# Three transposes per step of a mixer stage: from TensorE to SBUF-to-SBUF DMAs

### Which function is being tuned?

```python
h = layer_norm(x) * (1.0 + scale1) + shift1
proj = h @ w_in[l]
qa, ka, va, ra, lra, qb, kb, vb, gates = jnp.split(proj, SPLIT_POINTS, axis=-1)
...
o_a = gla_chunked(qa, ka, va, log_a)
y_a = (rms_norm(o_a, gla_norm_g[l]) * jax.nn.silu(ra...)).reshape(B, S, D)
...
y_b = swa_with_sinks(qb, kb, vb, swa_sinks[l]).reshape(B, S, D)
g_a, g_b = jnp.split(gates, N_BRANCH, axis=-1)
y = jax.nn.sigmoid(g_a) * y_a + jax.nn.sigmoid(g_b) * y_b
x = layer_norm_affine(ALPHA * x + gate1 * (y @ w_o[l]), ln1_g[l], ln1_b[l])
h2 = layer_norm(x) * (1.0 + scale2) + shift2
u = h2 @ w_up[l]
...
x = layer_norm_affine(ALPHA * x + gate2 * (f @ w_down[l]), ln2_g[l], ln2_b[l])
```

### What was edited?

Three of the five kinds of TensorE transposes in a step become transposing DMAs that SyncE issues, each of 128x1024 bf16, 256 KB, from SBUF to SBUF: the sliding attention's rotated queries (`turn_q`), the normed x of the next tile (`turn_x`), and the linear attention's queries and keys in one (`turn_qk`; they now lie in one tile `qk`, and the two halves of `kqT` have changed places). Their TensorE units, their banks and ScalarE's copies are gone. The modulation of x, before split between ScalarE and VectorE on its way out of PSUM, is done by VectorE alone, in place in SBUF, eight operations of 128x128. ScalarE's copy of y additionally waits for the query transpose of the next tile. The loop on SyncE now runs over all 33 steps: store of tile s-2, the three transposes, load of tile s+2. Tile 0 of x is still transposed by TensorE, and so are the sliding attention's keys, the probabilities and y.

```diff
-PE_STEP = [("kqT", "t", 0), ("lra", "s", 0), ("sc", "t", 0), ("wo", "w", 0), ("kv", "s", 0), ("A", "t", 0), ("wo", "w", 1), ("U", "t", 0), ("sc", "t", 1),
+PE_STEP = [("lra", "s", 0), ("sc", "t", 0), ("wo", "w", 0), ("kv", "s", 0), ("A", "t", 0), ("wo", "w", 1), ("U", "t", 0), ("sc", "t", 1),
            ("v", "s", 0), ("z", "s", 0), ("v", "s", 1), ("sc", "t", 2), ("o", "t", 0), ("qb", "s", 0), ("qb", "s", 1), ("pt", "t", 0), ("D", "s", 0),
            ("sc", "t", 3), ("q", "s", 0), ("k", "s", 0), ("pv", "t", 0), ("r", "s", 0), ("pt", "t", 1), ("r", "s", 1), ("pv", "t", 1), ("swaT", "s", 0),
-           ("ga", "s", 0), ("ga", "s", 1), ("xT", "n", 0), ("gb", "s", 0), ("gb", "s", 1), ("y", "t", 0)]
-ACT_STEP = [("kqT", "t", 0), ("lra", "s", 0), ("sc", "t", 0), ("kv", "s", 0), ("v", "s", 0), ("sc", "t", 1), ("z", "s", 0), ("v", "s", 1), ("ln1", "w", 0),
+           ("ga", "s", 0), ("ga", "s", 1), ("gb", "s", 0), ("gb", "s", 1), ("y", "t", 0)]
+ACT_STEP = [("lra", "s", 0), ("sc", "t", 0), ("kv", "s", 0), ("v", "s", 0), ("sc", "t", 1), ("z", "s", 0), ("v", "s", 1), ("ln1", "w", 0),
             ("sc", "t", 2), ("qb", "s", 0), ("qb", "s", 1), ("o", "t", 0), ("D", "s", 0), ("sc", "t", 3), ("ln", "n", 0), ("r", "s", 0), ("r", "s", 1),
-            ("swaT", "s", 0), ("ga", "s", 0), ("ga", "s", 1), ("xT", "n", 0), ("gb", "s", 0), ("gb", "s", 1), ("y", "t", 0)]
+            ("swaT", "s", 0), ("ga", "s", 0), ("ga", "s", 1), ("gb", "s", 0), ("gb", "s", 1), ("y", "t", 0)]
 DVE_STEP = [("sc", "t", 0), ("wo", "w", 0), ("kv", "s", 0), ("A", "t", 0), ("wo", "w", 1), ("sc", "t", 1), ("U", "t", 0), ("ln1", "w", 0), ("sc", "t", 2),
             ("z", "s", 0), ("ln", "n", 0), ("qb", "s", 0), ("pt", "t", 0), ("qb", "s", 1), ("D", "s", 0), ("sc", "t", 3), ("o", "t", 0), ("q", "s", 0),
             ("k", "s", 0), ("pv", "t", 0), ("pt", "t", 1), ("pv", "t", 1), ("xT", "n", 0), ("ga", "s", 1)]
...
-        qm = r2.put("qm", [128, 512], BF16)
-        km = r2.put("km", [128, 512], BF16)
+        qk = r2.put("qk", [128, 2, 512], BF16)
+        qm, km = qk[:, 0, :], qk[:, 1, :]
...
+            def turn_q(s):
+
+                sy.wait_ge(g_qtm.sem, g_qtm.of(s))
+                sy.wait_ge(a_qtm.sem, a_qtm.of(s, 1))
+                if s:
+                    sy.wait_ge(p_mix.sem, p_mix.of("sc", s - 1, 3))
+                sy.dma_start_transpose(out=qT[:, :, :], in_=qtm[:, :, :].rearrange("p a d -> p (a d)")).then_inc(d_qT.sem, d_qT.landed(s))
+
+            def turn_x(n):
+
+                sy.wait_ge(a_xn.sem, a_xn.of(n))
+                if n >= 2:
+                    sy.wait_ge(p_mix.sem, p_mix.of("gb", n - 2, 1))
+                else:
+                    sy.wait_ge(p_pre.sem, p_pre.of("G", NG - 1, 7))
+                sy.dma_start_transpose(out=hTs[n % 2][:, :, :], in_=xn[:, :]).then_inc(d_xT.sem, d_xT.landed(n))
+
+            def turn_qk(t):
+
+                sy.wait_ge(v_km.sem, v_km.of(t))
+                if t:
+                    sy.wait_ge(p_mix.sem, p_mix.of("o", t - 1, 1))
+                sy.dma_start_transpose(out=kqT[:, :, :], in_=qk[:, :, :].rearrange("p a b -> p (a b)")).then_inc(d_kq.sem, d_kq.landed(t))
+
+            for s in range(NSUB):
                 if s == LAST:
                     sy.wait_ge(d_cast_up.sem, d_cast_up.of(7))
                     load_up(0, 3)
-                store_x1(s - 2)
-                if s + 2 < NSUB:
+                if s >= 2:
+                    store_x1(s - 2)
+                turn_q(s)
+                if s + 1 < NSUB:
+                    turn_x(s + 1)
+                turn_qk(s)
+                if s >= 2 and s + 2 < NSUB:
                     load_x(s + 2)
...
             def lra(s, a):
                 bk = take(0, ("lra", s), a_lra, s)
-                te.wait_ge(a_hT.sem, a_hT.of(s))
+                if s == 0:
+                    te.wait_ge(a_hT.sem, a_hT.of(s))
                 te.wait_ge(v_hT.sem, v_hT.of(s))
...
-            def kqT_(t, a):
-                bkb = take(6, ("kqT", t), a_kqT, t)[:, :].bitcast(BF16)
-                te.wait_ge(v_km.sem, v_km.of(t))
-                for i in range(8):
-                    src = (km if i < 4 else qm)[:, (i % 4) * 128:(i % 4 + 1) * 128]
-                    m = te.transpose(bkb[:, i * 128:(i + 1) * 128], src, ident_bf[:, :])
-                done(m, p_mix, "kqT", t)
-
             def A_(t, a):
                 bk = take(7, ("A", t), v_AT, t)
-                te.wait_ge(a_kqT.sem, a_kqT.of(t))
+                te.wait_ge(d_kq.sem, d_kq.of(t))
                 for h in range(4):
-                    m = te.matmul(bk[:, h * 128:(h + 1) * 128], lhsT=kqT[:, h, :], rhs=kqT[:, 4 + h, :], start=True, stop=True)
+                    m = te.matmul(bk[:, h * 128:(h + 1) * 128], lhsT=kqT[:, 4 + h, :], rhs=kqT[:, h, :], start=True, stop=True)
...
-                        m = te.matmul(oap, lhsT=kqT[:, 4 + h, :], rhs=Tm[:, h, :], start=False, stop=True)
+                        m = te.matmul(oap, lhsT=kqT[:, h, :], rhs=Tm[:, h, :], start=False, stop=True)
...
             def sc(t, u):
                 bks = [take((6 if u == 1 else 4) + g, ("sc", t, u, g), a_P, t, u) for g in range(2)]
                 if u == 0:
-                    te.wait_ge(a_qT.sem, a_qT.of(t))
+                    te.wait_ge(d_qT.sem, d_qT.of(t))
                     te.wait_ge(a_kT.sem, a_kT.of(t))
...
             def swaT(s, a):
-                if s >= 0:
-                    bkb = take(6, ("qT", s), a_qT, s)[:, :].bitcast(BF16)
-                    te.wait_ge(g_qtm.sem, g_qtm.of(s))
-                    te.wait_ge(a_qtm.sem, a_qtm.of(s, 1))
-                    for c in range(8):
-                        m = te.transpose(bkb[:, c * 128:(c + 1) * 128], qtm[:, 2 * c:2 * c + 2, :].rearrange("p a d -> p (a d)"), ident_bf[:, :])
-                    done(m, p_mix, "qT", s)
                 bkb = take(0, ("kT", s), a_kT, s)[:, :].bitcast(BF16)
                 te.wait_ge(g_ktm.sem, g_ktm.of(s))
                 done(te.transpose(bkb[:, 0:128], ktm[:, :], ident_bf[:, :]), p_mix, "kT", s)
...
-                if n:
-                    after(p_mix, "xT", n - 1, 1)
+                if n > 1:
+                    after(d_xT, n - 1)
+                elif n:
+                    after(p_mix, "xT", 0, 1)
                 else:
                     after(p_pre, "G", NG - 2, 7)
                 act(xn[:, :], xr[xslot(n)][:, :], AF.Identity, a_xn, n, scale=rn[:, par, 1:2], bias=rn[:, par, 2:3])
...
-            def kqT_(t, a):
-                bkb = full(p_mix, ("kqT", t), "kqT", t)[:, :].bitcast(BF16).rearrange("p (i t) -> p i t", i=8)
-                if t:
-                    after(p_mix, "o", t - 1, 1)
-                act(kqT[:, :, :], bkb, AF.Copy, a_kqT, t)
...
-                    after(p_mix, "qT", s - 1)
+                    after(d_qT, s - 1)
...
             def swaT(s, a):
-                if s >= 0:
-                    bkb = full(p_mix, ("qT", s), "qT", s)[:, :].bitcast(BF16).rearrange("p (c t) -> p c t", c=8)
-                    if s:
-                        after(p_mix, "sc", s - 1, 3)
-                    act(qT[:, :, :], bkb, AF.Copy, a_qT, s)
                 bkb = full(p_mix, ("kT", s), "kT", s)[:, :].bitcast(BF16)
                 if s >= 1:
                     after(p_mix, "sc", s - 1, 3)
...
             def y(t, a):
                 bkb = full(p_mix, ("y", t), "y", t)[:, :].bitcast(BF16).rearrange("p (k t) -> p k t", k=KC)
+
+                if t + 1 < NSUB:
+                    after(d_qT, t + 1)
                 act(yT[:, :, :], bkb, AF.Copy, a_yT, t)
...
             def xT(n, a):
+                if n:
+
+                    after(d_xT, n)
+                    for kc in range(KC):
+                        done(ve.tensor_scalar(out=hTs[n % 2][:, kc, :], in0=hTs[n % 2][:, kc, :], scalar1=modcol[:, 1, kc:kc + 1],
+                                              scalar2=modcol[:, 0, kc:kc + 1], op0=ALU.mult, op1=ALU.add), v_hT, *((n,) if kc == KC - 1 else (n, kc)))
+                    return
                 bkb = full(p_mix, ("xT", n, 1), "xT", n, 1)[:, :].bitcast(BF16)
-                if n >= 2:
-                    after(p_mix, "gb", n - 2, 1)
-                if n == 0:
-                    after(v_one, "col")
+                after(v_one, "col")
...
-                    after(p_mix, "kqT", s - 1)
+                    after(d_kq, s - 1)
```

More of the change, by code:

```diff
@@ L160 @@
 LAST, PREV = NSUB - 1, NSUB - 2
-PE_TURN = [("kqT", LAST, 0), ("sc", LAST, 0), ("wo", PREV, 0), ("A", LAST, 0), ("wo", PREV, 1), ("sc", LAST, 1), ("fxT", -1, 0), ("sc", LAST, 2), ("o", LAST, 0), ("fhalo", 0, 0),
+PE_TURN = [("sc", LAST, 0), ("wo", PREV, 0), ("A", LAST, 0), ("wo", PREV, 1), ("sc", LAST, 1), ("fxT", -1, 0), ("sc", LAST, 2), ("o", LAST, 0), ("fhalo", 0, 0),
            ("fxT", 0, 0), ("pt", LAST, 0), ("fhalo", 0, 1), ("sc", LAST, 3), ("fxT", 0, 1), ("pv", LAST, 0), ("fxT", 0, 2), ("fhalo", 0, 2), ("pt", LAST, 1),
```

(14 more changed lines are left out.)

### What did one profiled run look like?

The page is one execution under the profiler, slowest core; times in us unless marked ns, Lnnn a source line. Parts: engine busy times, 40 slices in busy tenths (PEclk is TensorE's granted clock), DMA queues, the critical chain, the costliest instruction groups (busy, mean ns, idle before and its releaser), DMA issues.

```text
span 2741.3 us, 50906 instructions; the slowest of 8 cores (2732.5 to 2741.3 us)
## 1 busy us (share of the span) xinstructions
PE 2404.9 (88%) x14486; PEld 1181.2 (43%) x14486; DVE 1896.8 (69%) x3864; ACT 1511.2 (55%) x3257; POOL 1125.7 (41%) x1542
## 2 busy tenths in 40 slices
PE   2777878898999999999899998399999999999997
PEld 1333344444444444444444444244444444444443
DVE  3557656676667667666766766387877878787785
ACT  1545635566566666656666665264645546465552
POOL 2111033344344344434434433155555555545554
PEclk9789899999999999999999999599999999999999
DMA  9786121232321011110000005241021110111111
GB/s 180 139 147 135 62 78 37 53 74 51 61 61 47 25 47 47 30 42 32 32 17 32 32 16 167 67 154 70 32 78 44 57 69 33 70 32 70 39 39 47
DMA packets 75537, 174.37 MB, mean 64 GB/s; under 512 B 7465, under 2 KB 44841, under 8 KB 74578
## 3 DMA queue, kind: packets, MB, share of 16 engines
q1 hardware_dynamic: 48274, 128.10, 14.1%
q0 software_dynamic: 26992, 43.03, 10.4%
HBM read 180.03 MB, written 51.40 MB: 84 GB/s over the span
## 4 chain that ended last, share of the span: by engine, by line
PE 57%; DVE 20%; issue 9%; ACT 7%; DMA 4%; POOL 1%; DVEq 1%; ACTq 0%; POOLq 0%; another core or an unknown queue 0%; SPq 0%
PE bank L996 20%; PE bank L802 16%; PE bank L1008 10%; DVE mrow L1558 4%; DVE bank L1553 3%; DVE stats L1416 2%; DMA w_ga<-w_ada 2%; PE bank L743 2%; ACT L1029 1%; DVE ya L1634 1%; ACT P L1029 1%; ACT yT L1029 1%; PE bank L913 1%; DVE U L1588 1%; DVEq L1348 1%
## 5 line engine op out<-in xcount | busy, mean ns | idle before, releaser
L996 PE MATMUL bank<-h2T,w_up 128*128 128x512 bf16 x2816 | 615.1, 381 | 21.3 <-DVE acc L1750 15.1
L996 PEld LDWEIGHTS bank<-h2T,w_up 128*128 128x128 bf16 x2816 | 275.7, 98 | 358.7 <-issue 31.7
L1008 PE MATMUL bank<-w_down_sb,fbuf 128*128 128x512 bf16 x1408 | 307.6, 379 | 0.1
L1827 POOL TENSOR_TENSOR rn<-mv,small 128x1 f32<-128x1 f32 x162 | 34.1, 210 | 634.8 <-DVE mv L1421 633.8
L1747 DVE SCALAR_TENSOR_TENSOR acc<-bank,cw,acc 128x511 f32<-128x511 f32 x352 | 261.6, 743 | 42.9 <-ACT acc L1029 32.7
L1029 ACT ACTIVATE acc<-bank,cb,cw 128x512 f32<-128x512 f32 x352 | 272.1, 778 | 32.2 <-POOL fbuf L1967 31.1
L1750 DVE SCALAR_TENSOR_TENSOR acc<-bank,cw,acc 128x510 f32<-128x510 f32 x352 | 263.4, 748 | 37.7 <-DVE acc L1747 1.4
L1967 POOL TENSOR_TENSOR fbuf<-acc,acc 128x512 bf16<-128x512 f32 x176 | 224.0, 1273 | 30.8 <-ACT acc L1029 27.0
L1008 PEld LDWEIGHTS bank<-w_down_sb,fbuf 128*128 128x128 bf16 x1408 | 136.9, 98 | 161.5 <-issue 0.6
L1553 DVE COPY_PREDICATED bank<-cst,bank 128x256 f32<-128x256 int32 x264 | 111.3, 422 | 136.9 <-PE bank L905 134.6
L1029 ACT ACTIVATE halo<-bank 128x2 f32<-128x2 f32 x352 | 60.2, 171 | 223.2 <-PE bank L996 161.5
(11 more groups left out here) (251 smaller groups left out, 4818.7 us busy)
## 6 DMA issues: line engine op xcount, KB each, us to landing
xr<-x_main SPq DMA_DIRECT2D x33, 512.0 KB, 4.7
s_x<-xr SPq DMA_DIRECT2D x33, 512.0 KB, 3.3
xa<-s_x SPq DMA_DIRECT2D x33, 512.0 KB, 3.6
xb<-s_x SPq DMA_DIRECT2D x32, 512.0 KB, 3.5
out<-xb SPq DMA_DIRECT2D x32, 512.0 KB, 2.7
xr<-x_pre SPq DMA_DIRECT2D x31, 512.0 KB, 6.7
s_up<-w_up POOLq DMA_DIRECT2D x8, 1408.0 KB, 14.3
w_up<-s_up SPq DMA_DIRECT2D x11, 1024.0 KB, 7.9
```

The costliest lines, as they stand in the source:

```text
L996: m = te.matmul(bk[:, :], lhsT=w_up[c // 4][:, kc, (c % 4) * 128:(c % 4 + 1) * 128], rhs=h2T[:, kc, :], start=(kc == 0), stop=(kc == KC - 1))
L1008: m = te.matmul(bk[:, :], lhsT=fbuf[:, kk, s * 128:(s + 1) * 128], rhs=w_down[:, kk, half * 512:(half + 1) * 512], start=(kk == 0), stop=( ...
```

### How long did it take before?

| | before |
|---|---|
| median of 3 runs (lowest, highest) | 2746.48 us (2745.93, 2750.16) |
| profiled execution, its own time | 2743.0 us |
| span of the profiled core (8 cores: 2732.5 to 2741.3) | 2741.3 us |
| PE busy, share of the span | 2404.9 us, 88% |
| DVE busy | 1896.8 us, 69% |
| ACT busy | 1511.2 us, 55% |
| POOL busy | 1125.7 us, 41% |
| mixer stage, 420 to 1780 us: PE busy | 1189.25 of 1360 us |
| mixer stage: granted TensorE clock, DMA share | 0.97, 0.19 |

### What happened to the run time?

The edit saved 0.58% of the run time.

| | before | changed |
|---|---|---|
| first measurement, median of all runs | 2748.36 us | 2733.26 us |
| ratio, 95% interval | | 0.9942, 0.9925 to 0.996 |
| second measurement, another chip, median of all runs | 2746.42 us | 2731.68 us |
| ratio, 95% interval | | 0.9933, 0.9909 to 0.9957 |
| span of the profiled core | 2741.3 us | 2731.1 us |

The kernel is 15 to 18 us faster; 40 us were forecast. Some executions of any of these kernels are slow, with a lower granted clock on some or all cores (0.82 in the first profiled one of the changed kernel), so every ratio, with its interval, compares the fast runs alone, and the profile of the changed kernel is one of its second measurement.

The account below looks back on a forecast made before the run. TensorE was taken to set the pace of the mixer stage at 40 us a step; 0.45 and 0.82 us saved make 1.27 us in each of some 32 steps, 40 us, giving 2706 us, range 2690 to 2880.

Parts of the forecast that it names:

- 1.27 us in each of some 32 steps, 40 us: Mixer stage: 0.45 us of query transposes and a 0.82 us gate-projection gap leave each step's chain of waits, 40 us in all.
- The gap between the gate projections: TensorE's wait between gate projections for ScalarE's read of the one before, 1176.08 to 1176.90 us, goes: 0.82 us a step.
- The query transposes: The sliding attention's query transposes on TensorE, on the step's chain of waits, go: 0.45 us a step.
- I count nothing: Linear query and key transposes at the step's head save nothing, since the scores wait there for ScalarE's copy of y anyway.
- The price of a transposing DMA: A plain DMA of twice the bytes lands in 4.9 us; two transposes at such a price fit into the 11.8 us.
- The way to a slower kernel: Three slow transposing DMAs serialize; at 8 us each the step waits 4.2 us, kernel 2840 us; stalling rate four in ten.
- the estimate that eight of them add up to 10.5 us: Eight 128x128 DMA transposes at the skill page's 1309 ns simply add up, 10.5 us per transposing DMA; kernel about 3000 us.
- The room for x: Query and x transposes must both be done within 11.8 us from 1205.8, before modulation and the next step's projection at about 1219.8.
- VectorE's modulation of x: VectorE needs up to 2.2 us to modulate transposed x before the next step's first projection; four operations took 1.10 us.

### Why was the prediction right in direction and too large?

**Main cause: one late transpose, in the first step.** The forecast was 40 us less; the kernel became 15 to 18 us faster (ratio 0.9942, and 0.9933 in a second measurement). The step of the prediction that failed is "1.27 us in each of some 32 steps, 40 us": whether the DMAs fit into a step was read from one steady step and carried to all. In step 0 SyncE's list has eight loads of w_o ahead of the transposes, and each load from the third on waits for GpSimd to empty a buffer. The x of tile 1 was issued only at 415.67 us, and TensorE waited 19.4 us, once, before step 1. With nothing but these three issues moved ahead of the fifth load, x first, the projection began 19.7 us earlier and the kernel took 2708.47 us, ratio 0.986 (0.9843 to 0.9877): 38 us under the kernel before. That this is so near the forecast's 40 us has luck in it: the steady steps gained more than forecast, and the steps beside large casts and the end of the stage gave some of it back (all three below). The diff showed the new loop over SyncE's list, and the listing showed the loads ahead of it; that the first pass would stand behind them could have been read before the run.

**The steady step was right, its larger term somewhat small.** A step without a large cast beside it went from 40.17 to 38.78 us, 1.39 us against 1.27 us forecast. The gap between the gate projections, in which TensorE waited for ScalarE to read a bank, was put at 0.82 us. It is gone: without x's transposes in the ring of banks the four gate projections run as one piece of 6.92 us, and the two pieces before had 7.10 us beside the gap. With x alone back on TensorE a step took 39.75 us, 0.97 us more than without. The whole kernel was then 24 us slower, close to the 26 us that 0.82 us a step gives, but 32 times 0.97 us would be 31 us; x on TensorE also saves waits in other places (below). The query transposes were put at 0.45 us: with only the two query and key DMAs the step was 0.42 us under that of before.

**"I count nothing" for the linear queries and keys** was right for the step: with them back on TensorE it took 38.75 us against 38.78 us. In total time the difference was not resolved (2707 to 2723 us against 2703 to 2710 us).

**The price of a transposing DMA.** It was bounded by a plain DMA of twice the bytes, 4.9 us; 3.1 to 3.3 us were measured where no large cast was in flight. The way to a slower kernel that was given four chances in ten, three slow transposes in series that stall each step, did not come in the steady steps; beside the large casts it came in small. The Trainium skill, "VectorE: DVE Perf Modes", section "The three transpose paths", gives 1309 ns for a 128x128 DMA transpose. The trace does not agree with the estimate that eight of them add up to 10.5 us: all eight landed within 3.3 us, 0.4 us each. What that figure holds beside the transfer, no run here shows.

**The room for x.** It was put at 11.8 us, up to a projection at 1219.8 us; in the trace of the kernel before that projection begins at 1221.34 us, which leaves 1.5 us more. VectorE's modulation of x was put at up to 2.2 us; it took 3.91 us in a step in which GpSimd's add ran beside it. The error did little: in the 20 steps from 860 to 1640 us TensorE waited 1.2 us in all for the modulated x.

**What the sum left out: the large casts.** In steps in which GpSimd issues a cast of feed-forward weights of 1.4 MB, the cast is in flight beside the first two transposes, and they land after 12 to 13 us. The forecast took its DMA price from a later step, with a cast of 0.5 MB. TensorE then waits for x: after step 1, 5.0 to 18.7 us in total in the changed kernel and 4.0 to 19.4 us in that with the early issues, depending on the core. Moving the casts to the end of the step left 1.5 us or less on every core, yet the time hardly moved (2705.65 and 2708.91 us, against 2702.87 to 2710.42 us). On the profiled cores part of this wait had stood in for another, that for ScalarE's copy of y, which grew from 23.6 to 30.8 us; where the rest went is not shown. So this explains only a small part of the missing gain.
The Trainium skill, "DMA: Bandwidth & Descriptors", section "Issuing engines are not separate DMA queues", says that DMAs started by ScalarE, SyncE or GpSimd run on the same 16 DMA engines and interleave. The trace agrees as far as it shows: SyncE's query and x transposes took 13.1 and 12.0 us beside GpSimd's large casts, and 3.1 and 3.7 us in the same steps with the casts moved.

**What the sum left out: the bank of the last projection.** From ScalarE's copy of `lraT` (there is one in each step) in the last step to the end the eight cores took 1071.5 to 1076.2 us before, 1077.4 to 1083.6 us with the change, and 1074.1 to 1077.8 us with x back on TensorE and the other two kinds of transposes left with the DMAs. Most of the loss thus comes with x. The timelines of TensorE in the three kernels, in this order (1780 to 1800, 1764 to 1790 and 1768 to 1790 us), show it at the output projection of the last tile:

```profile
1787.95 3.61 PE L956 MATMUL bank<-w_o_sb,yT 128*128 128x512 bf16 x16
1777.08 5.30 PE L973 MATMUL bank<-w_o_sb,yT 128*128 128x512 bf16 x16 [4.09 <-DVE acc L1763]
1778.46 3.61 PE L965 MATMUL bank<-w_o_sb,yT 128*128 128x512 bf16 x16
```

With the change it waits 4.1 us for VectorE and then takes 1.7 us longer, at a granted clock that is 0.50 from 1779 to 1781 us and 1.00 through the same projection before: 5.8 us in all. The wait of 4.1 us stands on all eight cores in the profiles of the four kernels whose x goes through the DMAs, and on none of the three whose x TensorE transposes. The kernels' lists say why. Each tile of x but the first took two turns in the ring of three banks, 64 turns in all; without them the last output projection falls on bank 1 in place of bank 2, and the feed-forward part's up-projection just ahead of it has filled bank 1, so it must wait until VectorE has read that. The forecast counted only what x's leaving the ring saves. No run gives the projection its old bank back with x on the DMAs, so the reason rests on the lists and on these waits.

### What carries over to other kernels?

When work moves from an engine's list to a queue that another engine feeds in order, check the first pass as well as a steady one: what else stands ahead in that list, and what does it wait for? A steady step gave the right gain per step, and one misplaced issue at the start took half of the sum. A transfer's price is read where its neighbours are the same: beside a 1.4 MB cast the same transpose took four times as long. And when work leaves a ring of buffers, follow the ring to its end: everything behind takes other buffers than before, and one of them may still be full.

### What did the runs show of the hardware?

- A transposing DMA of 256 KB bf16 from SBUF to SBUF landed 3.1 to 3.3 us after its issue (medians of 11 each, 1200 to 1600 us). The issue itself held SyncE for 1.2 us at the least, and in steps with a 1.4 MB cast in flight (520 to 740 us) that of x, second in line, for 8.6 to 13.2 us.
- VectorE's eight 128x128 modulations, SBUF to SBUF, took 1.87 us together in step 1, where GpSimd did nothing beside them, and 3.91 us in a later step, where GpSimd's add of 2.38 us ran at the same time; the longest single one was 2.47 us against a median of 0.30 us. It cost little here (TensorE waited 1.2 us for it in 20 steps), since VectorE had the time. From a PSUM bank a single one took 0.34 us, and four of them 1.10 us.
- In the changed kernel TensorE stood idle for 4.1 us ahead of the last output projection; from 1779 to 1781 us, in the middle of that projection, its granted clock was 0.50, the lower of its two levels (1.2 GHz of 2.4), and the 16 matmuls took 5.30 us in place of 3.61 us at 1.00.
